# VectorE instead of GpSimd makes the low parts of the weights in the first net's down pass

**Trace summary.** One profiled execution on the slowest core, in us unless ns is written; L12 is line 12 of the kernel. 1 busy time (PEld: TensorE's weight loads), 2 busy tenths in 40 slices (PEclk: granted clock), 3 DMA queues, 4 the chain that ended last, 5 costly groups with the idle time before them and its releaser, 6 DMA issues. The chain is left out here.

```text
span 2856.4 us, 42040 instructions
## 1 busy us (share of the span) xinstructions
PE 2797.3 (98%) x16409; PEld 2386.4 (84%) x16409; DVE 1676.3 (59%) x2383; ACT 1302.8 (46%) x1881; POOL 781.3 (27%) x591
## 2 busy tenths in 40 slices
PE   8999999999999999999999999999999999999998
PEld 6888887879999999777798888888787788887888
DVE  7677567278888888513163045455628888885111
ACT  6676875164333443423252244444515444444331
POOL 3312230230000000354463344433424000005653
PEclk9999999999999999999999999999999999999999
DMA  9534434311222221867563443332433222227542
GB/s 343 146 112 112 130 86 157 128 41 54 70 71 73 69 67 65 306 219 255 177 228 87 135 112 95 90 89 79 147 99 103 89 83 88 85 65 260 163 132 71
DMA packets 347685, 355.90 MB, mean 125 GB/s; under 512 B 48083, under 2 KB 301362, under 8 KB 343904
## 3 DMA queue, kind: packets, MB, share of 16 engines
q1 hardware_dynamic: 338688, 324.03, 35.4%
q0 software_dynamic: 8768, 29.18, 3.4%
q10 hardware_dynamic: 32, 0.01, 0.0%
HBM read 284.02 MB, written 66.13 MB: 123 GB/s over the span
## 5 line engine op out<-in xcount | busy, mean ns | idle before, releaser
L3623 POOL TENSOR_TENSOR f_slotL<-f_slotS,f_slotH 128x512 fp32r<-128x512 f32 x121 | 164.1, 1365 | 672.7 <-ACT f_slotH L3600 672.4
L4645 POOL TENSOR_TENSOR slotL<-slotS,slotH 128x512 fp32r<-128x512 f32 x88 | 124.7, 1429 | 449.9 <-ACT slotH L4575 449.7
L3209 PE MATMUL ps<-zL,f_slotH 128*128 128x320 f32 x640 | 197.2, 309 | 1.4 <-DVE f_keptR L3267 1.4
L3209 PE MATMUL ps<-zH,f_slotH 128*128 128x320 f32 x640 | 197.8, 309 | 0.6 <-ACT f_snap L3065 0.6
L3209 PE MATMUL ps<-zH,f_slotL 128*128 128x320 f32 x640 | 197.8, 309 | 0.0
L2363 POOL TENSOR_SCALAR S<-S,rowstat 128x608 f32<-128x608 f32 (+1 forms) x63 | 136.1, 2160 | 200.0 <-DVE rowstat L2651 200.0
L3600 ACT ACTIVATE f_slotH<-f_slotS 128x512 fp32r<-128x512 f32 x132 | 82.4, 630 | 195.0 <-DMA f_slotS<-in_ffn_w_down_dram 194.2
L3209 PE MATMUL ps<-f_keptR,f_slotH 128*128 128x320 f32 x640 | 169.9, 309 | 0.0
L2564 ACT ACTIVATE S<-S,rowstat 128x640 f32<-128x640 f32 (+1 forms) x128 | 103.7, 812 | 144.5 <-DVE rowstat L2646 144.5
L4243 PE MATMUL ps<-zH,slotH 128*128 128x512 f32 x400 | 155.9, 390 | 1.2 <-DVE U L4340 1.2
L4243 PE MATMUL ps<-zL,slotH 128*128 128x512 f32 x400 | 155.7, 389 | 1.1 <-DVE slotL L4311 1.1
(11 more groups left out here) (521 smaller groups left out, 8314.7 us busy)
## 6 DMA issues: line engine op xcount, KB each, us to landing
f_slotS<-in_ffn_w_down_dram SPq DMA_DIRECT2D x132, 256.0 KB, 3.6
slotS<-in_ffn_w_down_dram SPq DMA_DIRECT2D x88, 256.0 KB, 2.6
wraw<-in_ffn_w_up_dram SPq DMA_DIRECT2D x36, 512.0 KB, 4.1
modw<-in_mod_w_dram POOLq DMA_DIRECT2D x16, 1024.0 KB, 6.5
wraw<-in_na_w_in_dram SPq DMA_DIRECT2D x32, 512.0 KB, 4.1
bias<-scratch_bias SPq DMA_DIRECT2D x512, 32.0 KB, 1.8
f_slotS<-in_ffn_w_up_dram SPq DMA_DIRECT2D x60, 256.0 KB, 2.9
scratch_h<-f_V SPq DMA_DIRECT2D x22, 640.0 KB, 2.9
```

The source lines that it names most:

```text
L3209: ins = nc.tensor.matmul(out_of(i, p, x), wt[:, w], z, start=(fresh and k == 0 and n == 0), stop=(k == 3 and n == 2), skip_group_check=True)
L3623: ops.tensor_tensor(m.f_L[p][:, :], m.f_S[p][:, :], m.f_H[p][:, :].bitcast(F32), ALU.subtract).then_inc(low_dve if by_dve(n) else low_pool, 1)
L4645: nc.gpsimd.tensor_tensor(m.slotL[slot(n)][:, :], m.slotS[slot(n)][:, :], m.slotH[slot(n)][:, :].bitcast(F32), ALU.subtract).then_inc(d_lo ...
```

**Old kernel.**

| what | value |
|---|---|
| median of 3 runs | 2861.39 us |
| profiled execution: time, span | 2858.21 us, 2856.4 us |
| TensorE matmuls busy | 2797.3 us, 98% |
| VectorE busy | 1676.3 us, 59% |
| ScalarE busy | 1302.8 us, 46% |
| GpSimd busy | 781.3 us, 27% |
| the pass, busy 1200 to 1240 us | TensorE 40.00, VectorE 2.17, ScalarE 11.16, GpSimd 22.21 us |
| GpSimd's low parts in the whole pass | 121, 164.1 us, mean 1365 ns |

**Task.**

```python
def conv_ffn(z, w_up, conv_w, conv_b, w_down):
    u = dwconv(z @ w_up, conv_w, conv_b, FFN_CONV // 2)
    g, v = jnp.split(u, 2, axis=-1)
    return (jax.nn.silu(g) * v) @ w_down
...
        xl = xl + mods[5] * conv_ffn(zl, ffn_w_up[l], ffn_conv_w[l], ffn_conv_b[l], ffn_w_down[l])
        if need_ctx:
            ...
            xc = xc + cmods[5] * conv_ffn(zc, ffn_w_up[l], ffn_conv_w[l], ffn_conv_b[l], ffn_w_down[l])
```

**Modification.** The function that says which low parts are VectorE's now also names chunks 7 to 87 (`PAGES` is 7, `THREE` is 88), the rest of the first two blocks. The first 7 stay with GpSimd, and the third block is as it was. VectorE issues the low part of chunk n + 7 in step n of its loop, behind the additions of step n and ahead of that step's activation low parts and modulation work.

```diff
     def by_dve(n):
-        return n >= THREE and n % 4 == 1
+        return PAGES <= n < THREE or n >= THREE and n % 4 == 1
```

**After the run.** Change in run time: +0.67%.

The change made the kernel slower: 2876.94 us (median of 4 runs, 2875.33 to 2879.97) against 2860.89 us for the kernel before in the same comparison (median of 4 runs, 2858.26 to 2861.82). The ratio is 1.0067, with a 95% interval of 1.0055 to 1.0079. The medians are 16.05 us apart, while the ratio stands for 19 us of 2861 and its interval for 15.7 to 22.6.

A forecast was written before the change was run, and what follows sets the result against it. The prediction took TensorE to bound the stretch where the change acts, with VectorE's queue order deciding the loss. It summed 7.3 + 2 + 6.4 = 16 us and forecast 2877 us, range 2869 to 2884.

The forecast's parts named there:

- TensorE is the limit, and a faster engine for the low parts buys nothing: About 1185 to 1440 us: TensorE is busy in practically every slice and loses nothing to GpSimd's 1.3 us low parts.
- Chunk 7's low part comes behind the last activation tiles, 7.3 us: Start of the pass: VectorE ends the activation low parts at 1193.64, so TensorE starts chunk 7 at 1194.3, not 1187.07.
- About 2 us of slower matmuls behind that wait: Behind chunk 7's wait: matmuls at 0.63 instead of 0.39 us for a while, estimated at 2 us.
- The turns of the modulation row come 2.1 us late, three times: Second layer's modulation groups: a chunk's low part ahead of the row copy delays each turn 2.1 us, about 6.4 for three.
- Nothing but waits at the turns: Three modulation turns: the forecast counted 2.1 us of lateness each, about 6.4 us, with no slower matmuls added.
- Nothing behind the pass gives it back: Behind the pass: none of the 16 us is recovered, as TensorE stays the limit.
- the predicted 16 us: Whole forecast loss: 7.3 at chunk 7, 2 of slower matmuls, 6.4 at the three turns.
- The rival: Copies find chunks landed, later waits absorb most of the start's 9.3 us: about 2864 us; chance of within 0.2%: 0.08.

**Why the prediction was right.**

The main cause of the measured 16 us: VectorE works its queue off in order, and four of the 81 moved low parts (the subtractions that make a weight chunk's rounding error) stand at places of that queue where something waits. That of chunk 7 came behind the last activation tiles and held TensorE up by 7.2 us. Those of chunks 36, 60 and 84, which had not landed, each stood ahead of the copy of a modulation row that TensorE then turns (transposes), and made that turn 2.1 us late. The rest is TensorE at a lower clock for a few matmuls behind such waits. With only these four chunks (7, 36, 60 and 84) on VectorE and the other 77 back on GpSimd the kernel took 2878.8 us, as slow as with all 81 (2876.9); with all 81 on VectorE and only their order altered at the two places it took 2859.06 us, ratio 1.0002 (0.9993 to 1.0011) to the kernel before.

The Trainium skill, "TensorE: Matmul & The Clock Gate", section "Architectural detail: the array is 16× 32×32, not 1× 128×128", says that VectorE's queue is strictly first in, first out. The trace agrees: the row copy waited 6.9 us after its modulation step was done, behind a subtraction whose chunk had not landed.

Point by point:

- **TensorE is the limit, and a faster engine for the low parts buys nothing.** Right. VectorE needs 0.69 us where GpSimd needs 1.29 (medians), and with the order altered at the two places the time did not move, 2859.06 us against 2858.56.
- **Chunk 7's low part comes behind the last activation tiles, 7.3 us.** Right in mechanism and size. The wait was 7.07 us, and it put TensorE back by 7.2 us. With the low parts of chunks 7 to 9 moved between the activation tiles and nothing else altered, the wait vanished and the kernel took 2868.61 us.
- **About 2 us of slower matmuls behind that wait.** An estimate, and near: it was 1.66 us in the profiled execution, and 2.15 and 2.61 us in those of two other kernels that kept this wait (the row copies put first, and only the four chunks moved).
- **The turns of the modulation row come 2.1 us late, three times.** Right: TensorE waited 1.95, 1.96 and 2.00 us, and from a group's last step to its turn it took 8.66 to 8.71 us instead of 6.54 or 6.55. With the row copy put ahead of the low part and nothing else altered, these waits vanished and the kernel took 2866.82 us.
- **Nothing but waits at the turns.** This term was sized too small: it allowed slower matmuls behind the first wait and none behind the turns. Behind the second and third turn, seven and six matmuls took 0.63 us or more instead of 0.39, which cost about 1.6 us at each turn (from the second turn to the next modulation step 4.92 us against 3.28). The granted clock was 0.50 from 1352.9 to 1355.5 us, behind the second turn, and 1.00 from 1345 to 1350, ahead of it.
- **Nothing behind the pass gives it back.** Almost: in the profiled execution the shift was 20.0 us where the attention begins its scores and 19.1 us at their end, so 0.9 us came back. The last pass of the program then lost another 3.0 us in this execution, at a place that the change leaves alone: one wait of 2.46 us against 1.07 before, and eight matmuls at the lower clock behind it. With the four chunks alone moved, as slow in the down pass, the last pass lost only 0.4 us, so the lateness of the down pass is not what brings this loss; what does is open.

So the pass itself lost 18.7 us in the profiled execution: 7.2 + 1.7 + 3 x 2.1 + 2 x 1.6 = 18.4, the rest being small differences. The medians are 16.05 us apart, which is at the lower end of the interval of the ratio, 15.7 to 22.6 us (0.0055 and 0.0079 of 2861); against the 16 runs of the kernel before that the experiments were compared with (2858.56 us) the distance is 18.4 us. So the predicted 16 us met the difference of the medians more closely than its sum deserves, and partly by luck: it left out about 3 us of slower matmuls at the turns, and the profiled executions differ in how many of these there are.

The rival was that the copies find their chunks landed earlier and that waits behind the pass absorb most of the rest, which would have left about 2864 us. It fell with the two kernels in which one place alone was altered: with the start alone altered the kernel took 8.3 us less than 2876.94, with the copies alone put first 10.1 us less, and with both 2859.06 us, which is 17.9 us less.

**What to carry to other kernels.**

Before work is moved to an idle, faster engine, the question is not its busy share but its queue: list what stands ahead of the new instruction and what stands behind it, and for each the moment at which its input is there. On VectorE, an instruction that waits for a transfer held up the later ones, so a short copy that another engine needs soon belongs ahead of it. Where the moved work did not hold the limiting engine up before, as here, the best that the right order did was to cost nothing.

**What the runs showed of the hardware.**

A wait of TensorE of some 2 us can be followed by a stretch at the lower of its two clock levels. Where a matmul of 512 columns starts each 0.23 us at 2.4 GHz, it starts each 0.43 us at 1.2 GHz. This came behind two of the three turns after the change (TensorE waits there for the copied modulation row), and behind all three both in the kernel in which only the order at the start was altered and in the one with only four chunks moved. In the two kernels whose row copies were put ahead of the low part, no turn waited and no such stretch followed. So a wait of 2 us cost 2.1 us or about 3.7. The length of the wait does not tell which: after the change 1.95 us at the first turn had no stretch behind it and 1.96 us at the second had one, and a wait of 2.08 us for the tile of chunk 5, which four of the kernels share, was followed by a stretch in three of them and by none in the fourth. The Trainium skill, "TensorE: Matmul & The Clock Gate", section "What's actually happening", says that the clock has two levels, set by how busy the array has lately been; the trace agrees, with a granted clock of 0.50 in the stretch behind the second turn and 1.00 ahead of it.

VectorE's own subtractions became faster where GpSimd stopped its own. Before the change, eight activation low parts took 9.26 us while GpSimd made three low parts and then one more. With only four chunks moved they took 7.07 us while GpSimd made two. After the change they took 4.88 us, when GpSimd did nothing but one memset at their start. The Trainium skill, "GPSIMD Engine Reference", section "1. Specifications", says that GpSimd shares its interfaces to the on-chip memory with VectorE and that VectorE's instructions with two inputs from there contend with it. The trace agrees, with 1.16 against 0.61 us for one subtraction; before the change and after it:

```profile
1181.66 9.26 DVE L3611 TENSOR_TENSOR zL<-zLraw,zH 128x512 fp32r<-128x512 f32 x8
```

```profile
1183.25 4.88 DVE L3611 TENSOR_TENSOR zL<-zLraw,zH 128x512 fp32r<-128x512 f32 x8
```

It brought no time here, since VectorE then waited 5.78 us for ScalarE anyway.
